# A chunk's heads times their gates, one slot later on VectorE

## What was changed

VectorE's product of chunk k-1's heads with norms and gates leaves the end of slot k. It stands in slot k+1, behind the first half of the next chunk's state update and ahead of the next reciprocals. ScalarE, which overwrites the heads (`hs`) in slot k+1, waits for the product there, and no longer ahead of the copy of the denominators; ahead of that copy it now waits for VectorE's sum of the heads of the chunk before. The operations and their sizes are the same, and TensorE's order too.

```diff
@@ ScalarE, slot
                     act.wait_ge(*psum_full.at(("den", cg)))
                     if cg > 0:
-                        act.wait_ge(*dve_sb.at(("hg", cg - 1)))
+                        act.wait_ge(*dve_free.at(("O", cg - 1, 1, 1)))
                     if cg < OWN - 1:
                         act.copy(dnS, of(("den", cg))[:, 8:12])
                     act.activation(rr, of(("den", cg))[:, 0:8], AF.Abs).then_inc(act_free.tick(("den", cg)))
                 if 0 <= k - 1 < nch:
                     act.wait_ge(*dve_sb.at(("rr", cg)))
+                    if cg > 0:
+                        act.wait_ge(*dve_sb.at(("hg", cg - 1)))
@@ VectorE, slot
+                def heads_out(ch):
+
+                    dve.wait_ge(*act_sb.at(("rn", 4 * it + ch)))
+                    dve.wait_ge(*pool_sb.at(("og", it, ch)))
+                    for h in range(4):
+                        o_ = og[ch][:, h * 256:(h + 1) * 256]
+                        ins = dve.scalar_tensor_tensor(o_, hs[:, h * 256:(h + 1) * 256], rn[:, h:h + 1], o_, ALU.mult, ALU.mult)
+                    ins.then_inc(dve_sb.tick(("hg", 4 * it + ch)))
+
@@
                     if cg < OWN - 1:
                         state_half(0)
+                if 0 <= k - 2 < nch:
+                    heads_out(k - 2)
+                if 0 <= k - 1 < nch:
                     dve.wait_ge(*act_free.at(("den", cg)))
                     dve.tensor_tensor(r8, r8, thr[:, :, cg, :], ALU.max).then_inc(dve_sb.tick(("rr0", cg)))
@@
                     ins.then_inc(dve_free.tick(("st", c)))
-                if 0 <= k - 1 < nch:
-                    dve.wait_ge(*act_sb.at(("rn", cg)))
-                    dve.wait_ge(*pool_sb.at(("og", it, k - 1)))
-                    for h in range(4):
-                        o_ = og[k - 1][:, h * 256:(h + 1) * 256]
-                        ins = dve.scalar_tensor_tensor(o_, hs[:, h * 256:(h + 1) * 256], rn[:, h:h + 1], o_, ALU.mult, ALU.mult)
-                    ins.then_inc(dve_sb.tick(("hg", cg)))
```

## What the kernel has to compute

```python
D_MODEL = 1024; BATCH = 4; SEQ = 8192; MLSTM_HEADS = 4; MLSTM_DK = 128; MLSTM_DV = 256; MLSTM_CHUNK = 128
def step(carry, xs):                      # one chunk of 128 tokens
    ...
    s = jnp.einsum('bhtd,bhsd->bhts', q_, k_) * d
    num = jnp.einsum('bhts,bhsv->bhtv', s, v_) + inter[..., None] * jnp.einsum('bhtd,bhvd->bhtv', q_, C)
    den = jnp.sum(s, axis=-1) + inter * jnp.einsum('bhtd,bhd->bht', q_, n)
    h = num / jnp.maximum(jnp.abs(den), jnp.exp(-m_t))[..., None]
    ...
    C = decay[..., None, None] * C + jnp.einsum('bhsv,bhsd->bhvd', w[..., None] * v_, k_)
    ...
def mlstm_mixer(xn, w_in, b_gates, head_norm, w_out):
    ...
    h = (h_fwd + h_bwd).transpose(0, 2, 1, 3)
    h = h * lax.rsqrt(jnp.mean(jnp.square(h), axis=-1, keepdims=True) + EPS)
    h = h * head_norm.astype(jnp.float32).reshape(MLSTM_HEADS, MLSTM_DV)
    h = h.reshape(B, S, V_WIDTH) * jax.nn.sigmoid(o.astype(jnp.float32))
    return h.astype(xn.dtype) @ w_out
def sqrelu_mlp(xn, w1, w2):
    return jnp.square(jax.nn.relu(xn @ w1)) @ w2
```

## Where the time went without the edit

| | before |
|---|---|
| time, median of 3 runs | 3764.77 us (3759.3 to 4265.3) |
| the profiled execution, its time | 3759.57 us |
| its span on the slowest core (core 1) | 3757.8 us |
| spans of the 8 cores | 3714.2 to 3757.8 us |
| PE busy | 3455.6 us (92%) |
| DVE, ACT, POOL busy | 1705.7, 1482.0, 565.0 us |
| chain that ended last | PE 79%, DMA 8%, DVE 5%, ACT 4%, issue 3% |
| mean granted TensorE clock, core 1 | 0.968 of full speed |
| L1274, the product that moves | x132, 85.8 us busy, 56.9 us of idle before it (<-ACT sb L946) |

### Profiler output for the unedited kernel

The page is one execution under the profiler, slowest core; times in us unless marked ns, Lnnn a source line. Parts: engine busy times, 40 slices in busy tenths (PEclk is TensorE's granted clock), DMA queues, the critical chain, the costliest instruction groups (busy, mean ns, idle before and its releaser), DMA issues.

```text
span 3757.8 us, 60335 instructions; the slowest of 8 cores (3714.2 to 3757.8 us)
## 1 busy us (share of the span) xinstructions
PE 3455.6 (92%) x19351; PEld 1692.4 (45%) x19351; DVE 1705.7 (45%) x3360; ACT 1482.0 (39%) x2989; POOL 565.0 (15%) x548
## 2 busy tenths in 40 slices
PE   7999957888899999999999999999999999999798
PEld 4555523433344444444444444444444444444543
DVE  4776534352335533453345344533453345332443
ACT  4445534332334433443344344434443444242432
POOL 1111130320103110311031103110311031000101
PEclk9999978999999999999999999999999999999899
DMA  9988769789954445444444544455444554454833
GB/s 236 167 159 173 193 145 188 185 171 197 181 186 148 160 153 185 135 163 163 174 147 143 181 165 146 148 181 170 146 149 179 161 157 142 163 155 151 278 135 107
DMA packets 130809, 626.27 MB, mean 167 GB/s; under 512 B 30657, under 2 KB 40426, under 8 KB 71596
## 3 DMA queue, kind: packets, MB, share of 16 engines
q1 hardware_dynamic: 108540, 564.90, 46.1%
q0 software_dynamic: 21968, 57.51, 12.3%
HBM read 636.84 MB, written 91.79 MB: 194 GB/s over the span
## 4 chain that ended last, share of the span: by engine, by line
PE 79%; DMA 8%; DVE 5%; ACT 4%; issue 3%; SPq 1%; POOL 0%; DVEq 0%; ACTq 0%; POOLq 0%
PE ps L436 33%; PE ps L670 21%; PE ps L454 14%; DMA sb<-wscr 5%; PE ps L418 2%; PE ps L446 1%; DMA rec<-sb 1%; DVE sb L1274 1%; DMA sb<-a_rows 1%; ACT sb L773 1%; DMA sb<-wpk 1%; DVE sb L1279 1%; DVE sb L1260 1%; PE ps L616 1%; PE ps L544 1%
## 5 line engine op out<-in xcount | busy, mean ns | idle before, releaser
L436 PE MATMUL ps<-sb 128*128 128x512 bf16 (+1 forms) x6816 | 1457.1, 373 | 60.1 <-DMA sb<-wscr 37.1
L436 PEld LDWEIGHTS ps<-sb 128*128 128x128 bf16 x6816 | 653.1, 99 | 835.0 <-issue 100.1
L670 PE MATMUL ps<-sb 128*128 128x512 bf16 (+1 forms) x4352 | 940.6, 377 | 46.2 <-DVE sb L1279 28.4
L670 PEld LDWEIGHTS ps<-sb 128*128 128x128 bf16 x4352 | 421.8, 100 | 540.7 <-issue 82.1
L454 PE MATMUL ps<-sb 128*128 128x512 bf16 x2704 | 615.2, 385 | 25.0 <-DMA sb<-wscr 11.2
L1302 DVE SCALAR_TENSOR_TENSOR sb<-ps,sb 128x512 f32<-128x512 f32 (+1 forms) x544 | 360.0, 668 | 550.9 <-PE ps L436 445.7
L1279 DVE TENSOR_TENSOR sb<-ps,sb 128x512 f32<-128x512 f32 (+1 forms) x272 | 181.1, 666 | 854.0 <-PE ps L670 717.6
L957 ACT ACTIVATE sb<-sb 128x512 bf16<-128x512 f32 (+1 forms) x544 | 329.4, 610 | 508.8 <-DVE sb L1302 508.6
L780 ACT ACTIVATE sb<-sb 128x512 bf16<-128x512 f32 (+1 forms) x536 | 286.7, 567 | 543.1 <-PE ps L418 259.6
L454 PEld LDWEIGHTS ps<-sb 128*128 128x128 bf16 x2704 | 259.4, 99 | 330.1 <-issue 44.6
L1539 POOL TENSOR_TENSOR sb<-sb 128x512 f32<-128x512 f32 (+1 forms) x136 | 176.2, 1298 | 1499.6 <-DVE sb L1329 1498.7
(11 more groups left out here) (164 smaller groups left out, 2510.0 us busy)
## 6 DMA issues: line engine op xcount, KB each, us to landing
sb<-wscr SPq DMA_DIRECT2D x383, 1024.0 KB, 5.7
sb<-x SPq DMA_DIRECT2D x46, 1024.0 KB, 12.4
wscr<-wpk POOLq DMA_DIRECT2D x45, 1024.0 KB, 17.1
sb<-rec SPq DMA_DIRECT2D x33, 769.0 KB, 7.0
rec<-sb SPq DMA_DIRECT2D x66, 256.0 KB, 8.4
sb<-a_rows SPq DMA_DIRECT2D x66, 256.0 KB, 4.8
out<-sb SPq DMA_DIRECT2D x16, 1024.0 KB, 10.0
sb<-wscr SPq DMA_DIRECT2D x25, 512.0 KB, 4.1
```

The source lines that it names most:

```text
L436: ins = pe.matmul(ps[:, 0:T], lhsT=wt[:, kc, m * 128:(m + 1) * 128], rhs=rhs[kc][:, 0:T], start=(kc == 0), stop=(kc == n - 1))
L670: ins = pe.matmul(ps[:, 0:T], lhsT=wt[:, kc, :], rhs=h1T[kc][:, 0:T], start=(kc == 0), stop=(kc == 31))
```

## Timing with the edit

Change in run time: -1.4%.

The changed kernel takes 3706.13 us (median of 4), the kernel before 3762.03 us beside it: a ratio of 0.9857, with a 95% interval of 0.9837 to 0.9876.

The account below looks back on a forecast made before the run. TensorE was taken to set the time almost everywhere, waiting for VectorE in the MLP slots; 44 us of waits plus 12 us of clock minus 5 us of new waits gave 51 us off 3764.77, so 3714 us, range 3692 to 3748 us.

Parts of the forecast that it names:

- TensorE sets the time, and waits for VectorE in the slots: Slots between tiles of the MLP's second product: TensorE waited 25.1 us for state updates, 22.6 us for additions to the residual.
- The product and its wait are the tail of the slot, 3.0 to 5.5 us: End of VectorE's slot: 1.37 us idle for ScalarE's roots, then a product of 1.67 or 4.11 us, all taken away.
- In the new place only a part of it counts: Ahead of the reciprocals, VectorE was idle 1.36 us anyway, so only 0.3 to 2.8 us of the product is added.
- About 4 us of the waits stay, and 5 us of new ones: TensorE, 1100 to 3440 us: 4 us stay behind slots without product; 5 us new where the product is held up.
- The clock, 12 us: Tiles after long TensorE waits took 9.41 against 7.07 us; one such tile in five of seven blocks, 12 us gained.
- Nothing counted outside the stretch from 1100 to 3440 us: Slots standing alone at the start of the main part: a few microseconds at most, none counted.
- The way to the other side, with the product held up in its new place in every slot: Product takes 4.11 us, reciprocals come 2.8 us later, TensorE waits; 3797 us. Slower by over 2%: chance 0.04.
- the 51 us of the sum: Total predicted gain, from the waits of seven blocks, the clock and new short waits: 1.4% of 3764.77 us.

## Looking back

### Why the prediction was right, and which of its terms were not

The main cause: in the slots between the tiles of the MLP's second product, VectorE's work on a chunk ended with a wait for ScalarE's roots, 1.37 us long and 2.93 us in the last such slot of a block, and with the product of the heads with their gates, of 1.67 us alone, but of up to 4.25 us where GpSimd's products ran beside it. Everything that TensorE needs next from VectorE stood behind this: the addition that frees the PSUM bank of the tiles, and the first half of the next state update. With the wait for the roots taken out and nothing else moved (a constant column in place of the norms), the mean over the cores was 3687.4 us against 3737.9 us of the kernel before, as good as the changed kernel's 3691.2 us. With GpSimd's products cut short and the wait for the roots left in, it was 3707.0 against 3743.1 us. So the wait for the roots is the cause, and it costs in two ways. It let the product run into GpSimd's, which made the state update late: that is most of the gain, 36 us as far as that run parts it. And by itself it made the addition late: with GpSimd's products cut short TensorE still waited 22.7 us for the addition between 1100 and 3440 us in the mean of the cores (23.7 us before), and only 11.5 us without the wait for the roots.

Point by point:

- **TensorE sets the time, and waits for VectorE in the slots: right.** In the mean of the eight cores all of TensorE's waits fell from 276.4 to 246.6 us, by 29.8 us. The clock term below adds an estimated 18 us; together that is 48 us, and the mean span of the two profiled executions fell by 47.7 us. Single cores scatter about this: on core 0 the waits fell by 40.0 us and the span by 40.8 us, on core 1 by 39.2 us and 68.8 us.
- **The product and its wait are the tail of the slot, 3.0 to 5.5 us: right in size, incomplete in cause.** The prediction took the 1.37 us of wait and the product of 1.67 or 4.11 us as separate parts. In the slots with GpSimd's products they aren't: these began at 1920.69 us and VectorE's at 1920.89 us, and without the wait all the product's instructions between 1100 and 3440 us took 46.8 us instead of 63.5 us in the mean of the cores (41.8 instead of 68.4 us on core 1).
- **In the new place only a part of it counts: right.** In its new place the product took 3.38, 4.05 and 1.67 us in three slots that follow one another, so it is still held up, but with its roots long ready and mostly in time that VectorE had to spare. Cut to 16 of 1024 columns there, it left the mean over the cores at 3687.4 us, 4 us below the changed kernel, or 9 us if each is taken against the kernel before that was measured beside it.
- **The place behind the first half matters, which the prediction took for granted.** With the product ahead of it, the mean over the cores was 3718.1 us and TensorE waited 29.4 us again for the first half between 1100 and 3440 us: 20 us of the gain are left. The wait for the addition stayed small, 11.6 us.
- **"About 4 us of the waits stay, and 5 us of new ones": too small, both.** The wait for the addition kept 11.4 us (17 waits of up to 0.9 us). Two waits appeared, 13.4 us: 9.4 us for the masking of the scores and 4.0 us for ScalarE, which copies the transposes out of the bank that the next scores need. So in the stretch that the sum was made from, these waits fell by 22.9 us on core 1 and not by 39 us.
- **The clock, 12 us: the right mechanism, somewhat small.** After 3.64 us of idle a tile's 32 matmuls took 9.41 us, after the change 7.07 us; the granted clock in such a block rose from 0.95 to 1.00. The prediction counted five such tiles between 1100 and 3440 us; core 1 had eight, of 8.75 to 9.56 us, 15.6 us more than at 7.07 us each, and the mean of the cores was 14.8 us. After the change no core had one. Over the whole span the mean granted clock of the cores rose from 0.9698 to 0.9744, which is (1 - 0.9698) x 3737.8 - (1 - 0.9744) x 3690.1 = 18 us of full-speed time, if TensorE is busy throughout; an estimate. From 1927 to 1938 us of the kernel before, TensorE was busy without a gap and its mean granted clock was 0.75, a mean of full speed (2.4 GHz) and half of it (1.2 GHz). The Trainium skill, "TensorE: Matmul & The Clock Gate", in the table of the two states in Part 1, puts an idle array at 1.2 GHz and a busy one at 2.4 GHz; the trace agrees.
- **Nothing counted outside the stretch from 1100 to 3440 us: a small miss.** On core 1, TensorE's wait for the state update outside it fell from 4.8 to 3.2 us and that for the addition from 5.8 to 1.2 us.
- **The way to the other side, with the product held up in its new place in every slot: half of it happened.** The product was held up in two of four slots, and the reciprocals came later for it, but TensorE's next work was mostly not yet due; what it cost lies within the 13.4 us of new waits.
- **ScalarE's looser wait, which the prediction didn't price, gives nothing alone.** By itself the kernel took 3755.6 against 3756.3 us, ratio 1.000 (0.9965 to 1.0035). The new order without it had a mean over the cores of 3698.8 us, which three executions don't part clearly from the changed kernel's 3691.2 us.

The forecast range of 3692 to 3748 us held the measured 3706 us, by a mechanism that was right in the main. That the forecast of 3714 us came so near is partly luck. In the mean of the cores the stretch gave 27.0 us of waits and 14.8 us of clock, 42 us in place of the 51 us of the sum; the rest came from outside the stretch, and from a slowest core that fell by 56 us where the mean of the cores fell by 47 us.

### What to carry to other kernels

When an engine that others wait for ends its share of a step with a wait for a third engine, look for work that can take that wait's place, and put the waiting operation one step later, where its input is long ready. Put it behind, not ahead of, whatever frees a bank or buffer for the bottleneck. And don't price a wait by its idle time alone: look at which operations start during it on an engine whose work stretches that of the waiting one, since here products behind 1.37 us of waiting took up to 2.6 us longer than alone.

### What the runs showed of the hardware

A product on VectorE with two operands in SBUF is stretched by products of GpSimd that run beside it: four instructions took 1.67 us alone and 4.05 to 4.25 us beside 3.7 to 3.9 us of GpSimd's, and with GpSimd's products cut short no instruction on core 7 was longer than 515 ns (median 479). Even an instruction on 8 columns is: in the kernel before, the maximum ahead of the reciprocals (L1242, both operands in SBUF) took 1.26 us, to the end of GpSimd's L1473, and 0.17 us at 1913.95 us. Operations with one operand in PSUM weren't stretched: the first half of the state update took 0.86 us beside the same L1473, and 0.87 us elsewhere. Core 1 of the kernel before:

```profile
1925.43 2.50 POOL L1473 TENSOR_TENSOR sb<-sb 128x512 f32<-128x512 f32 x2 [1.11 <-DMA sb<-a_rows]
1925.91 0.86 DVE L1229 SCALAR_TENSOR_TENSOR sb<-sb,ps 128x256 f32<-128x256 f32 x2
1926.69 1.26 DVE L1242 TENSOR_TENSOR sb<-sb 128x8 f32<-128x8 f32 x1
```

The Trainium skill, "SBUF — State Buffer", section "Who interferes with whom", says that a VectorE instruction with two SBUF inputs contends with a GpSimd instruction that reads SBUF, and one with at most one SBUF input doesn't, outside certain modes; by that rule, the traces agree on both counts.

How long the product took went with how much of it ran beside GpSimd's. The longest, 4.05 to 4.25 us, began within 0.3 us of GpSimd's start, before or behind it; those of 3.38 and 3.46 us began 0.93 us behind it and 0.43 us ahead of it. What was not expected is that a kernel's schedule can fall into this by its own waits, slot after slot.

What stays open: the new wait of TensorE for the masking of the scores, 9.4 us on core 1 between 1100 and 3440 us, all but vanishes when the product is cut to 16 columns (at most 1.8 us on a core), but that buys only 4 to 9 us in the mean; where the rest of it goes is not shown.
